# Output projection with its per-tile norms on staggered steps, and conditioning sums moved within the input projection

### Which function is being tuned?

```python
def layer(x, c, ...):
    mod = (silu(c) @ w_ada + b_ada)               # 6 x 1024 conditioning figures, prompt and sample
    sh1, sc1, g1, sh2, sc2, g2 = split(mod, 6)
    u = layer_norm(x) * (1 + sc1) + sh1
    q, k, v, ... = split(u @ w_in, ...)           # input projection
    oa, ob, oc = ...                              # three groups of attention heads
    o = concat([group_rms(oa), group_rms(ob), group_rms(oc)]) * g_out
    x = layer_norm(ALPHA * x + g1 * (o @ w_out)) * ln1_g + ln1_b    # output projection, first norm
    u = layer_norm(x) * (1 + sc2) + sh2                             # second norm
    f = square(relu(u @ w1)) @ w2
    x = layer_norm(ALPHA * x + g2 * f) * ln2_g + ln2_b
```

### What was edited?

- The conditioning tiles that GpSimd multiplies and ScalarE sums (`ADA_B`) go from 24 to 21; three more go to VectorE, which takes its first two before the cache sums. ScalarE's sums ahead of its first read are dropped, and the rest stand later among its reads.
- In the output projection two scalings of 64 columns go from VectorE to GpSimd, and GpSimd's last two weight splits wait for the first turned rows.
- The second figures of a tile are taken three steps after its first (two steps after for ScalarE's sums); epsilon enters as the bias of the logarithm. The sample tile's norms, gain and bias are done by VectorE after the loop. The stores of the rows count on four semaphores, not two.

The hunks left out declare the epsilon tile and semaphores, and renumber their counts.

```diff
@@ -47,7 +47,7 @@
 CHUNKS = IN_CH - V_CH + OUT_CH + 2 * MLP_BLK
 ADA_PE = (5, 8)
 ADA_SLOTS = 6
-ADA_B = 24
+ADA_B = 21
 R_STEPS, G_STEPS = 3, 11
 CW = 2048
 Q_TILES, K_TILES = 8, 6
...
@@ -795,19 +798,19 @@
                                      row_b[h:h + 1, :].rearrange("a (q n) -> a q n", q=1).broadcast_to([1, P, EXT_B]))\
                             .then_inc(b_bias, 16)
                     sp.wait_ge(t_lo, KT + 1)
-                    sp_conditions(sp, "B", l, 0, 1)
+                    sp_conditions(sp, "B", l, 0, 2)
                     sp.wait_ge(b_dve, R_STEPS)
                     sp.dma_start(scr_r[:, :], r_o[:]).then_inc(b_rout, 16)
-                    sp_conditions(sp, "B", l, 1, 3)
+                    sp_conditions(sp, "B", l, 2, 3)
                     sp_weights(sp, l, 4, 1)
-                    sp_conditions(sp, "B", l, 3, 4)
+                    sp_conditions(sp, "B", l, 3, 5)
                     sp_weights(sp, l, 5, 1)
                     for t in range(3):
-                        sp_conditions(sp, "B", l, t + 4, t + 5)
+                        sp_conditions(sp, "B", l, t + 5, t + 6)
                         store_k(t)
                     sp_weights(sp, l, 6, 1)
-                    sp_conditions(sp, "B", l, 7, 8)
                     for t in range(3, 6):
+                        sp_conditions(sp, "B", l, t + 5, t + 6)
                         store_k(t)
                     sp_weights(sp, l, 7, 1)
                     for t in range(NTT):
...
@@ -915,7 +918,6 @@
                     load_tile(0)
                     load_tile(1)
                     read_turned_rows(act, 0, 8, 0)
-                    sums(0, 4)
 
                     def read(n, m, done, dst, scale):
                         act.wait_ge(b_mm, done)
...
@@ -930,7 +932,7 @@
                         for m in range(2):
                             read(n, m, 2 * n + m + 1, tile(Q_TILES + 2 * n + m), 1.0)
                             if n >= 1:
-                                sums((4, 6, 10, 14)[2 * n + m - 2], (6, 10, 14, 18)[2 * n + m - 2])
+                                sums((0, 6, 9, 12)[2 * n + m - 2], (6, 9, 12, 12)[2 * n + m - 2])
                     for j in range(NTT * V_CH):
                         n, t = j // NTT, j % NTT
                         act.wait_ge(b_mm, K_EV + j + 1)
...
@@ -938,12 +940,13 @@
                             act.sem_inc(w_used, 1)
                         act.activation(v_tok[0:rows_of(t), t, n * VC:(n + 1) * VC], psum[0:rows_of(t), j % 6, 0:VC],
                                        ACT.Copy).then_inc(b_ev, 1)
-                        if t >= 1:
-                            sums(8 * n + 18 + t - 1, 8 * n + 18 + t)
+                        if t >= (2 if n == 2 else 1):
+                            q = 8 * n + 12 + t - (2 if n == 2 else 1)
+                            sums(q, q + 1)
                     for q in range(Q_TILES):
                         read(K_CH + V_CH + q // 2, q % 2, V_EV + q + 1, tile(q), QSCALE)
                         if q < 2:
-                            sums(42 + 3 * q, 45 + 3 * q)
+                            sums(35 + 5 * q, (40, 2 * ADA_B)[q])
                         if q == 0:
                             act.wait_ge(b_gdve, 5)
                             act.activation(g_e[:], g_u[:], ACT.Exp, scale=-1.0).then_inc(b_gact, 1)
...
@@ -958,19 +961,20 @@
                     split_turned_rows(own, 0, 8, 0)
 
                     plan_v = ada_tiles["B", l]
+                    cond = Own(dve, dve_step)
+                    if l > 0:
+                        dve.wait_ge(b_c, 32)
                     own = Own(dve, b_dve)
                     dve.wait_ge(b_rld, 16)
                     own.did(dve.tensor_tensor_scan(r_y[:, ::-1], one[:].broadcast_to([CROWS, P]), r_x[:, ::-1], 0.0,
                                                    ALU.mult, ALU.add))
+                    conditions(cond, plan_v[0:2], c_rows, ada_junk_v[:])
                     dve.wait_ge(b_small, 1)
                     own.did(dve.tensor_copy(r_o[:, P - 1:P], psum[0:CROWS, 7, 0:1]))
                     own.settle()
                     own.did(dve.tensor_scalar(r_o[:, 0:P - 1], r_y[:, 1:P], r_o[:, P - 1:P], None, ALU.add))
 
-                    own = Own(dve, dve_step)
-                    if l > 0:
-                        dve.wait_ge(b_c, 32)
-                    conditions(own, plan_v[0:3], c_rows, ada_junk_v[:])
+                    conditions(cond, plan_v[2:5], c_rows, ada_junk_v[:])
                     dve.wait_ge(b_rout, 16)
                     for t in range(NTT):
                         r = rows_of(t)
...
@@ -980,10 +984,10 @@
                             dve.wait_ge(b_kt, 2 * t + half + 1)
                             dve.tensor_copy(k_st[0:r, 384 * half:384 * half + 384], psum[0:r, 6 + half, 0:384])\
                                 .then_inc(b_kev, 1)
-                        if t < 5:
-                            conditions(own, plan_v[t + 3:t + 4], c_rows, ada_junk_v[:])
-                    own.settle()
-                    add_bias(own, l, 16 + ADA_B, 48, mods, None)
+                        if t < 6:
+                            conditions(cond, plan_v[t + 5:t + 6], c_rows, ada_junk_v[:])
+                    cond.settle()
+                    add_bias(cond, l, 16 + ADA_B, 48, mods, None)
 
                     own = Own(dve, b_gdve)
                     dve.wait_ge(b_kout, stored_k)
...
@@ -1626,18 +1630,25 @@
                     sp_weights(sp, l, UP0, 1)
                     for t in range(NTT):
                         r = rows_of(t)
-                        sp.wait_ge(f_x1, t + 1)
-                        sp.dma_start(scr_x1[t * P:t * P + r, :], x_all[0:r, t, :]).then_inc(f_st[t % 2], 16)
+                        if t < NPT:
+                            sp.wait_ge(f_x1, t + 1)
+                        else:
+                            sp.wait_ge(f_last, 1)
+                        sp.dma_start(scr_x1[t * P:t * P + r, :], x_all[0:r, t, :]).then_inc(f_st[t % 4], 16)
 
                 @block.gpsimd
                 def _(pool):
                     own = Own(pool, pool_row)
                     pool.wait_ge(f_figures, 1)
                     pool.tensor_tensor(scaled_ident[2][:], ident_rows, figure_columns(2, P), ALU.mult).then_inc(f_rms, 1)
+                    for g, c0 in ((1, 640), (2, 704)):
+                        x = x_all[:, 0:NPT, c0:c0 + HD]
+                        pool.tensor_tensor(x, x, figure_columns(g, HD), ALU.mult).then_inc(f_rms, 1)
+                    pool.wait_ge(t_lo, (KT + 1) + 2)
                     for j in (2, 3):
                         pool_split(pool, IN_CH + j, (IN_CH + j) % 2, wo_hi[j], wo_lo[j])
                     pool.wait_ge(f_ln, 32)
-                    for t in range(NTT):
+                    for t in range(NPT):
                         r = rows_of(t)
                         x = x_all[0:r, t, :]
                         pool.wait_ge(f_yn, t + 1)
...
@@ -1672,9 +1683,7 @@
                         if k in (0, 3):
                             pe.wait_ge(f_rms_bc, 1 + k // 3)
                         if k == 5:
-                            pe.wait_ge(f_rms_bc, 4)
-                        if k == 6:
-                            pe.wait_ge(f_rms, 1)
+                            pe.wait_ge(f_rms, 3)
                         for t in range(NPT):
                             out, x = wide[3][:, t * P:(t + 1) * P], x_all[:, t, k * P:(k + 1) * P]
                             if k == 5:
...
@@ -1727,20 +1736,29 @@
 
                     own = Own(act, act_step)
 
-                    def roots(t, count):
+                    def roots(n):
+
+                        t = min(n, NPT)
                         r = rows_of(t)
-                        act.wait_ge(f_var, count)
+                        act.wait_ge(f_var, n + 1)
                         own.did(act.activation(fig[0:r, 1, t:t + 1], fig[0:r, 0, t:t + 1], ACT.Ln))
                         own.settle()
                         own.did(act.activation(fig[0:r, 2, t:t + 1], fig[0:r, 1, t:t + 1], ACT.Exp, scale=-0.5), f_root)
 
-                    def norm(t, count, done):
+                    def second_roots(t):
+
+                        r = rows_of(t)
+                        own.did(act.activation(fig[0:r, 1, t:t + 1], fig[0:r, 0, t:t + 1], ACT.Ln, scale=1.0 / D, bias=eps[0:r, :]))
+                        own.settle()
+                        own.did(act.activation(fig[0:r, 2, t:t + 1], fig[0:r, 1, t:t + 1], ACT.Exp, scale=-0.5), f_sum)
+
+                    def norm(t, done):
+
                         r = rows_of(t)
                         x = x_all[0:r, t, :]
-                        act.wait_ge(f_fig, count)
                         own.did(act.activation(x, x, ACT.Identity, bias=fig[0:r, 3, t:t + 1], scale=fig[0:r, 4, t:t + 1]), done)
 
-                    def second_stats(t):
+                    def second_sums(t):
 
                         r = rows_of(t)
```

(107 more changed lines are left out.)

### What does the profiler show before the change?

One profiled execution on the slowest core, in us unless ns is written; L12 is line 12 of the kernel. 1 busy time (PEld: TensorE's weight loads), 2 busy tenths in 40 slices (PEclk: granted clock), 3 DMA queues, 4 the chain that ended last, 5 costly groups with the idle time before them and its releaser, 6 DMA issues. The chain is left out here.

```text
span 3321.7 us, 47352 instructions
## 1 busy us (share of the span) xinstructions
PE 2924.8 (88%) x18646; PEld 2791.0 (84%) x18646; DVE 1568.4 (47%) x3302; ACT 871.4 (26%) x1716; POOL 1511.7 (46%) x683
## 2 busy tenths in 40 slices
PE   6898899677799999999879898985949999999992
PEld 6898789465799999999879897983838999999992
DVE  6241688565433333333752409876554333333246
ACT  1332566324300110001123316653242100011001
POOL 2695595124444343443128928832243434434331
PEclk6999999888899999999669999997979999999995
DMA  6342211331111111110533503123211111111103
GB/s 246 124 149 75 76 48 37 121 118 52 53 52 38 51 45 44 51 38 25 204 138 116 182 15 89 45 70 118 97 41 57 40 49 51 38 51 41 47 13 117
DMA packets 117546, 254.18 MB, mean 77 GB/s; under 512 B 42628, under 2 KB 79016, under 8 KB 103892
## 3 DMA queue, kind: packets, MB, share of 16 engines
q1 hardware_dynamic: 110484, 227.01, 19.7%
q10 hardware_dynamic: 6912, 25.17, 2.2%
HBM read 217.45 MB, written 42.45 MB: 78 GB/s over the span
## 5 line engine op out<-in xcount | busy, mean ns | idle before, releaser
L373 PE MATMUL psum<-u_hi,w_hi 128*128 128x352 f32 x2016 | 654.3, 325 | 37.1 <-ACT v_rows L939 20.1
L373 PE MATMUL psum<-u_lo,w_hi 128*128 128x352 f32 x2016 | 654.4, 325 | 0.0
L373 PE MATMUL psum<-u_hi,w_lo 128*128 128x352 f32 x2016 | 653.8, 324 | 0.0
L1951 DVE SCALAR_TENSOR_TENSOR acc_t<-psum,mods,acc_t 128x704 f32<-128x704 f32 x720 | 376.2, 578 | 275.0 <-PE psum L373 275.0
L373 PE MATMUL psum<-h_hi,w_lo 128*128 128x352 f32 x1536 | 495.3, 322 | 0.0
L373 PE MATMUL psum<-h_lo,w_hi 128*128 128x352 f32 x1536 | 495.0, 322 | 0.0
L373 PE MATMUL psum<-h_hi,w_hi 128*128 128x352 f32 x1536 | 494.3, 322 | 0.0
L352 POOL CAST w_hi<-w_raw 128x2048 fp32r<-128x2048 f32 (+1 forms) x88 | 171.3, 1947 | 637.7 <-DVEq L1944 357.4
L354 POOL TENSOR_TENSOR w_lo<-w_raw,w_hi 128x2048 fp32r<-128x2048 f32 (+1 forms) x88 | 435.0, 4943 | 7.1
L373 PEld LDWEIGHTS psum<-u_hi,w_hi 128*128 128x128 f32 x2016 | 382.0, 189 | 38.4 <-issue 38.2
L1934 DVE TENSOR_TENSOR h_relu<-h_relu 128x1056 f32<-128x1056 f32 x64 | 112.2, 1753 | 634.3 <-ACT h_relu L1924 634.3
(11 more groups left out here) (252 smaller groups left out, 5395.6 us busy)
## 6 DMA issues: line engine op xcount, KB each, us to landing
w_raw<-in_w_all SPq DMA_DIRECT2D x86, 1024.0 KB, 4.8
w_ada_b<-in_w_ada_t ACTq DMA_DIRECT2D x48, 512.0 KB, 3.4
w_ada<-in_w_ada_k SPq DMA_DIRECT2D x13, 1024.0 KB, 18.1
row_tiles<-in_x_prompt SPq DMA_DIRECT2D x16, 512.0 KB, 7.8
w_ada_v<-in_w_ada_t SPq DMA_DIRECT2D x16, 512.0 KB, 3.5
scr_o<-o_head SPq DMA_DIRECT2D x32, 256.0 KB, 2.6
row_tiles<-scr_o SPq DMA_DIRECT2D x16, 512.0 KB, 7.4
x_between_norms<-row_tiles SPq DMA_DIRECT2D x16, 512.0 KB, 2.6
```

The lines of the kernel that those rows point to most:

```text
L373: mm = pe.matmul(out[:, b, :], w[s][:, c:c + P], a[:, k, b * NB:(b + 1) * NB], start=(k == 0 and w is w_hi and a is a_hi), stop=(k == n - ...
L1951: ins = dve.scalar_tensor_tensor(a, y, mods[:, 40 + m, c:c + 1], a, ALU.mult, ALU.add)
```

### How long did it take before?

| | |
|---|---|
| median of 3 runs | 3324.83 us (3321.04 to 3326.35) |
| profiled execution | 3323.5 us, span 3321.7 us |
| mean granted TensorE clock | 0.923 of full speed |
| TensorE matmul (PE) busy | 2924.8 us, 88% |
| VectorE (DVE) busy | 1568.4 us, 47% |
| GpSimd (POOL) busy | 1511.7 us, 46% |
| ScalarE (ACT) busy | 871.4 us, 26% |

### What was expected?

TensorE was taken to sit idle behind the other engines in two stages of each of two layers. Savings of 2 x (22 + 6 + 13) = 82 us lead from 3324.8 to about 3243 us, range 3222 to 3272.

### Did it help?

New time over old: 0.9953, so close to no change.

The changed kernel takes 3307.68 us (median of 5 runs, 3305.38 to 3310.52) against 3322.94 us before (5 runs of the same session): a ratio of 0.9953, 95% interval 0.9941 to 0.9964; by the medians 15.3 us less. The profiled execution's span is 3303.5 us, at a mean granted TensorE clock of 0.928. The forecast was 3243 us, with 3222 to 3272 as its range: the direction held, the size did not.

What follows compares the result with a forecast made beforehand.

Steps and rivals of the forecast that it cites:

- End of the output projection: After the stage's last matmul: second norm three steps later lets VectorE keep up; wait 21 us instead of 43, 22 per layer.
- allowance of about 6 us for sharing with GpSimd's weight split: Behind the output projection's last matmul: about 6 us added to some 15 us of sample tile work, making 21 us.
- Start of the output projection: Two scalings leave VectorE's path to the first split, 7.27 us of a 9.2 us wait; 6 us per layer taken.
- Input projection: Conditioning sums moved later and three more tiles on VectorE: net gain of 13 us per layer.
- the 8.5 us wait: Input projection, first read: this wait goes without four of ScalarE's sums ahead of that read.
- 5 us back: Input projection: GpSimd's split of chunk 2 moves behind the first reads' products; 5 us of the gain is given back.
- the 10.6 us wait: Input projection, wait on the value reads: removed by seven products fewer before the query chunks.
- Three more tiles on VectorE fit its idle time: Input projection: VectorE takes three more conditioning tiles in its idle time; no cost was put on them.
- strongest way to a slower kernel: Input projection: GpSimd's products hold ScalarE's sums, delaying reads and splits about 7 us per chunk; 98 us, 3341 us; slower 0.04.

### Why the prediction missed

The main cause: the input projection, forecast to give 13 us per layer, cost 16.5, because ScalarE's conditioning sums, moved later, hold up GpSimd's weight splits, for which TensorE then waits 33.7 us per layer. With the input projection of before and the new output projection the kernel took 3274.85 us, 0.9854 of the time before; the whole change stands at 0.9953. The difference, 33 us over two layers, is what the moved conditioning work costs. The forecast was 82 us and the medians show 15.3. Of the 67 us missing, the input projection makes about 59 (26 forecast, 33 lost) and the output projection about 10 (56 forecast, 46.4 measured by itself). The waits that the forecast worked with are those of one layer, though it calls them sums over both; its total is not touched by that.

**End of the output projection: held.** The forecast was that a second norm three steps later lets VectorE keep up with TensorE and leaves 21 us behind the last matmul instead of 43. VectorE came to wait 5.3 us for TensorE in each of its last steps, and the idle time was 22.04 us. Even the allowance of about 6 us for sharing with GpSimd's weight split was needed: the sample tile's norm on VectorE took 4.91 us beside the subtraction of that split and 0.80 us in its second norm, with GpSimd idle.

**Start of the output projection: near.** The forecast was 6 us per layer from moving two scalings off VectorE. The first output matmul came 8.3 us sooner after the stage's start (29.9 us against 38.2), but from there to the last matmul the stage took 4.0 us more (115.8 against 111.8): the delayed splits slowed VectorE's subtraction on two turned rows from 1.23 to 5.46 us, and TensorE waited 3.5 us for them. That leaves 4.3 us. Both halves together gave 25.3 us per layer by the traces, against a forecast of 28, and 46.4 us for both layers by the runs of the output projection alone.

**Input projection: the step that failed.** The prediction said that without four sums ahead of the first read the 8.5 us wait goes, that GpSimd's later split of chunk 2 gives 5 us back, and that seven products fewer before the query chunks (in the code, 35 of ScalarE's sums instead of 42) remove the 10.6 us wait. These terms add up to 14.1 us; it took 13. Both waits on reads went, and the third key chunk (chunk 2) came 3.7 us late; but at the place of the 10.6 us, ahead of the query chunks, TensorE now waited 7.0 us for a split. What the forecast left out is what the later sums do to every other split. GpSimd works in order, its products of a chunk stand ahead of the next split, and it has two product buffers, so each product waits for ScalarE's sum of the product two before. Once those sums stand behind ScalarE's reads of the chunk that TensorE is working on, GpSimd cannot go on until TensorE has, and TensorE cannot go on until GpSimd has split. GpSimd waited 16 times for sums in one input projection, 45.6 us, instead of 4 times, 20.9 us; TensorE waited six times for a split, 33.7 us, where it had waited for ScalarE's reads before, 20.3 us. The forecast counted products; what mattered is where they wait, not how many there are.

With the sums back in their earlier places and VectorE's three more tiles kept, the waits on splits fell to 0.5 us and the kernel to 0.9887 of the time before: about 22 of the 33 us are due to the late sums. In that kernel all 42 sums again stand ahead of the query reads, and the wait there came back at 11.2 us: the reads that it waits for stand behind sums whose products come after a split. In the change, with 35 ahead, that wait on reads was gone, as forecast; but the next split, behind products that wait for the sums after the first query read, came 9.0 us late. With nothing changed but the places of the value chunks' sums, two behind each of tiles 1 to 4 instead of one behind each tile, the kernel took 3289.84 us, 16 us less than the whole change. With VectorE's conditioning sums cut to a sixteenth and the sums left late, 27.1 us of waits on splits stayed (one run): the late sums alone make most of them.

**"Three more tiles on VectorE fit its idle time": a second, smaller miss.** VectorE's own time was there, but a conditioning reduction is not free for GpSimd: its product of 2.39 us took 2.78 to 2.91 us where VectorE's reductions ran beside it. With the sums in their earlier places, the kernel with VectorE's part moved was 9 to 11 us slower than the one with the input projection of before. Whether the tiles or their earlier start weigh more was not separated.

**The other side.** The prediction's own strongest way to a slower kernel had ScalarE, held by GpSimd's products, delaying splits by 7 us on each of seven chunks. It was the nearest to what came: six chunks, 5.6 us each on average. The engines stood the other way round, GpSimd held by ScalarE's sums, and the output projection's gain covered it. It deserved a term in the sum, not a chance of 0.04.

The stage grew by 19.6 us in layer 0, while TensorE's waits grew only by 11.3 (33.7 against 22.4 with 2.1 us on VectorE's copies). The rest is slower matmuls: TensorE was busy 270.5 us in the stage for 1787 matmuls, against 262.1 us for 1788 before, at a mean granted clock of 0.92 against 0.94. The clock is lower behind the waits. Three stretches of the trace after, around two waits (columns: stretch, its length, busy us of PE, PEld, DVE, ACT and POOL, granted clock, DMA share, GB/s):

```profile
266.00:280.00 14.00, 13.49 (x70) 13.49 (x71) 3.07 (x4) 0.00 (x0) 2.77 (x2) 0.80 0.23 75
280.00:292.00 12.00, 12.00 (x76) 11.86 (x74) 0.73 (x1) 6.71 (x12) 9.21 (x4) 1.00 0.27 89
...
301.00:314.00 13.00, 12.89 (x68) 12.89 (x69) 0.49 (x3) 0.00 (x0) 6.53 (x3) 0.82 0.25 82
```

TensorE had been idle for 7.0 us ahead of the first stretch and for 9.0 us ahead of the last; in both the clock averages about 0.8 of full speed, between its levels of 1.2 and 2.4 GHz, and in the stretch between it is 1.00. Shorter waits do it too: in the 4.2 us behind the wait of 4.66 us ahead of the second value chunk the clock was 0.59, and 1.00 in the 5 us behind those. Six waits of 3.7 to 9.0 us, where there were two of 8.5 and 10.6 us and some of about 1 us, mean more slow starts. What each costs was not measured by itself.

### What carries over to other kernels?

When sums or other reads are moved later on one engine, follow the buffers that they free to the engine that fills them, and ask what stands behind that in its order: an in-order helper that waits for the busy engine's current chunk cannot prepare its next one. A wait that a move removes is a gain only if no other wait on the same path has grown in its place, so redo the whole loop, producer, buffer, consumer, per chunk, before counting it. And where a change has two parts in different stages, time each part alone: here one gave 46 us and the other took 33 back.

### What was not expected of the hardware?

VectorE operations beside GpSimd's were held for most of GpSimd's operation, not slowed by a share: a scaling of 32 x 1024 that began 0.15 us after a GpSimd subtraction of 4.51 us took 4.91 us, and 0.80 us alone; a subtraction of 128 x 1024 that began 0.50 us after one of 4.88 us took 5.46 us, and 1.23 us undisturbed. The Trainium skill, page "SBUF — State Buffer", section "SBUF: two separate sides", says that VectorE, when it runs in a mode that uses two ports or takes two inputs from SBUF while GpSimd reads SBUF, shares a pair of ports with GpSimd under an exclusive lock, so that whichever comes second blocks until the other's instruction ends. The traces here agree for the subtraction, which has two inputs in SBUF: it ends 1.08 us after GpSimd's, about its own time. The scaling ends 0.55 us after GpSimd's, as it would under that lock; in which mode it ran no trace here shows.
